# Early expert weights, another order of the down loads, and the final norm's row by products

**Profiler page.** The page is one execution under the profiler, slowest core; times in us unless marked ns, Lnnn a source line. Parts: engine busy times, 40 slices in busy tenths (PEclk is TensorE's granted clock), DMA queues, the critical chain, the costliest instruction groups (busy, mean ns, idle before and its releaser), DMA issues.

```text
span 688.3 us, 9022 instructions
## 1 busy us (share of the span) xinstructions
PE 624.1 (91%) x3573; PEld 385.4 (56%) x3573; DVE 298.3 (43%) x438; ACT 200.9 (29%) x382; POOL 105.0 (15%) x140
## 2 busy tenths in 40 slices
PE   1789999999999989999999999989999997788993
PEld 0257888876766767667886787534344432222331
DVE  5799879335316567334594746400000000000025
ACT  5378823333334113012003026032122211112312
POOL 6890000001001321001000001111111111110101
PEclk9999999999999999999999999999999999999997
DMA  9943031289755656774353569999999999999952
GB/s 363 426 184 111 29 123 31 95 292 378 258 201 221 211 196 255 281 270 160 135 231 135 232 244 380 368 403 423 418 422 419 420 421 418 421 422 419 346 218 91
DMA packets 30585, 190.55 MB, mean 277 GB/s; under 512 B 5849, under 2 KB 6493, under 8 KB 15312
## 3 DMA queue, kind: packets, MB, share of 16 engines
q1 hardware_dynamic: 21280, 168.94, 61.7%
q0 software_dynamic: 7968, 18.31, 7.5%
q10 hardware_dynamic: 1296, 2.73, 1.0%
HBM read 183.71 MB, written 16.40 MB: 291 GB/s over the span
## 4 chain that ended last, share of the span: by engine, by line
PE 72%; DMA 16%; DVE 4%; SPq 4%; issue 1%; ACT 1%; POOL 0%; DVEq 0%; ACTq 0%; POOLq 0%
PE bank L537 35%; PE bank L902 10%; PE bank L932 6%; DMA weights<-in_p_down 6%; DMA working<-in_p_down 5%; DMA weights<-in_p_ada 4%; PE bank L635 3%; PE bank L515 2%; PE bank L486 2%; DMA working<-in_p_ada 2%; PE bank L546 1%; PE bank L623 1%; SPq L1088 1%; SPq L1120 1%; PE bank L605 1%
## 5 line engine op out<-in xcount | busy, mean ns | idle before, releaser
L537 PE MATMUL bank<-parts,parts 128*128 128x512 f32 x1080 | 259.1, 398 | 3.7 <-DVE working L1759 2.0
L537 PEld LDWEIGHTS bank<-parts,parts 128*128 128x128 f32 x1080 | 200.3, 188 | 62.4 <-issue 13.5
L1963 DVE TENSOR_TENSOR working<-working,bank 128x256 f32<-128x256 f32 x16 | 6.7, 421 | 195.8 <-ACT working L1432 195.8
L902 PE MATMUL bank<-weights,working 128*64 128x512 f32 x320 | 71.0, 593 | 0.0
L932 PE MATMUL bank<-weights,working 128*64 128x512 f32 x176 | 45.3, 661 | 15.2 <-DMA weights<-in_p_down 11.2
L1655 DVE TENSOR_TENSOR parts<-weights,parts 128x4096 fp32r<-128x4096 f32 (+1 forms) x10 | 40.0, 3999 | 31.6 <-ACT parts L1248 31.5
L902 PEld LDWEIGHTS bank<-weights,working 128*64 128x64 f32 x320 | 25.0, 137 | 43.4 <-issue 43.4
L1451 ACT ACTIVATE working<-bank,working 128x512 f32<-128x512 f32 x32 | 20.4, 684 | 77.0 <-PE bank L932 77.0
L902 PE MATMUL bank<-working 128*64 128x512 f32 x192 | 42.7, 592 | 0.0
L932 PEld LDWEIGHTS bank<-weights,working 128*64 128x64 f32 x176 | 14.3, 150 | 38.9 <-issue 26.7
L1248 ACT CAST parts<-weights 128x4096 fp32r<-128x4096 f32 x9 | 32.6, 3622 | 5.5 <-DMA weights<-in_p_in 3.4
(11 more groups left out here) (303 smaller groups left out, 717.0 us busy)
## 6 DMA issues: line engine op xcount, KB each, us to landing
weights<-in_p_up SPq DMA_DIRECT2D x19, 2048.0 KB, 24.6
weights<-in_p_in SPq DMA_DIRECT2D x11, 2048.0 KB, 9.5
weights<-in_p_down SPq DMA_DIRECT2D x10, 2048.0 KB, 24.0
working<-in_p_up SPq DMA_DIRECT2D x8, 2048.0 KB, 24.0
working<-in_p_ada SPq DMA_DIRECT2D x12, 1024.0 KB, 6.5
working<-in_p_down SPq DMA_DIRECT2D x10, 1024.0 KB, 28.1
weights<-in_p_ada SPq DMA_DIRECT2D x4, 2048.0 KB, 18.9
working<-in_p_up SPq DMA_DIRECT2D x8, 1024.0 KB, 26.7
```

The costliest lines, as they stand in the source:

```text
L537: ins = mm(o[:, :], x[:, k, 128 * t:128 * t + 128], w[:, k, lo:lo + 512], start=k == 0 and n == 0, stop=k == kt - 1 and n == 2)
L902: ins = mm(ps[2 + u][64 * e:64 * e + 64, :], xgT[:, u, k, 64 * e:64 * e + 64], up_places[place][e][:, o_:o_ + 512], start=k == 0, stop=k = ...
```

**Old kernel.**

| what | before |
|---|---|
| median of three runs | 690.31 us (690.18 to 692.28) |
| the profiled execution, its time | 690.13 us |
| its span in the trace | 688.3 us |
| TensorE busy | 624.1 us (91%) |
| VectorE busy | 298.3 us (43%) |
| ScalarE busy | 200.9 us (29%) |
| read from HBM, written | 183.71 MB, 16.40 MB |
| chain that ended last | PE 72%, DMA 16%, DVE 4%, SPq 4% |

**Reference program.**

```python
n2 = modulate(rmsnorm(x, p['norm2']), sh2, sc2)
# hmoe: for each group gi of 8 experts, d = 1024, f = 256
h = silu(einsum('td,edf->tef', t, w1[gi])) * einsum('td,edf->tef', t, w3[gi])
out = out + einsum('tef,efd->td', h * gate[:, gi, :, None], w2[gi])
x = x + gt2[:, None, :] * out
y = rmsnorm(x, final_norm)
```

**Modification.** The order of SyncE's loads: half 6's second expert (1 MiB) and a quarter of pair 1's up weights (0.5 MiB) are loaded ahead of the first down weights; the spare place for the former lies elsewhere in memory, and some small tables were moved for it. From pair 6 on, a pair's down weights are issued ahead of the next up half. The router's weights are loaded behind the g1 products instead of early on. The final norm's row is no longer loaded as 128 copies of a row (0.5 MiB): its two halves are loaded as rows and spread over the partitions by two products and two copies on ScalarE. In the tail VectorE multiplies tile 0 by its norm before it gates tile 2.

```diff
-        late_spread = at(WR, 2, 128)
-        sq2 = at(B0 + 9216, 512)
+        sq2 = at(DEAD, 512)
-        spread = at(B0 + 9216 + D, 2, 128)
-        bdiag = at(B0 + 9216 + D + 256, 36)
+        spread = at(WR, 2, 128)
+        bdiag = at(DEAD + 512, 36)
-    up_places = [...] + [[at(WORDS - 2 * D, HALF), spare_up]]
+    up_places = [...] + [[at(WORDS - 2 * D, HALF), at(B0 + 9600, HALF)]]
...
 # TensorE, gate_row
-                j = hf if m == 1 else 2 + hf
+                j = 2 + hf if m == 2 else hf
...
-            pe.wait_ge(S["tables_in"], 48)
+            pe.wait_ge(S["bb_in"], 32)            # ahead of the router
...
                 if i == PAIRS - 2:
-                    pe.wait_ge(S["bb_in"], 32)
+                    pe.wait_ge(S["bb_in"], 80)
                     gate_row("g2", 2, 0, 0, 7)
                     gate_row("g2", 2, 0, 1, 4)
+                    gate_row("norm", 3, 0, 0, 3)
                 if i == PAIRS - 1:
                     gate_row("g2", 2, 1, 0, 7)
                     gate_row("g2", 2, 1, 1, 2)
+                    gate_row("norm", 3, 0, 1, 4)
+                if i == PAIRS - 1:
+                    copied(pe, ("norm", 0, 0))
                 up(i // 2, i % 2, i == 1)
+            copied(pe, ("norm", 0, 1))
...
 # SyncE
-                    sp.dma_start(wr, A["w_router"]).then_inc(S["tables_in"], 16)
+                    sp.dma_start(spread, A["c_spread"]).then_inc(S["tables_in"], 16)
...
             def first_up(u):
                 free_place(u * 2 * UP, (u + 1) * 2 * UP)
-                for h in range(2):
-                    up_half(2 * u + h)
+                up_half(2 * u)
+                if u == 0:
+                    up_half(1)
+                else:
+                    sp.dma_start(wup[:, 1, 0, 2048:3072], A["p_up"][1, :, 0, 2048:3072]).then_inc(S["up_place3"], 16)
+                    sp.dma_start(wup[:, 1, 1, 2048:4096], A["p_up"][1, :, 1, 2048:4096]).then_inc(S["up_place3"], 16)
...
             up_half(4)
             up_half(5)
+            up_half(6, 1)
+            sp.wait_ge(S["s0_out2"], 32)
+            sp.dma_start(wup[:, 1, 0, 3072:4096], A["p_up"][1, :, 0, 3072:4096]).then_inc(S["up_place3"], 16)
             first_down(0)
             first_up(0)
+            multiplied(sp, ("g1", 1, 1))
+            sp.dma_start(wr, A["w_router"]).then_inc(S["bb_in"], 16)
             first_up(1)
...
             multiplied(sp, "router")
-            sp.dma_start(late_spread, A["c_spread"]).then_inc(S["bb_in"], 16)
-            sp.wait_ge(S["tr_done"], 1)
-            up_half(6, 1)
+            sp.dma_start(spread, A["c_spread"]).then_inc(S["bb_in"], 16)
+            for hf in range(2):
+                row = A["final_norm"][512 * hf:512 * hf + 512].unsqueeze(0)
+                sp.dma_start(adab[32 * hf:32 * hf + 1, :], row).then_inc(S["bb_in"], 16)
             for q in range(PLACES, 2 * PAIRS - 1):
-                up_load(q)
+                if q % 2 == 1 or q < PLACES + 6:
+                    up_load(q)
                 if q % 2 == 0:
                     down_load((q - PLACES) // 2 + 3)
+                if q % 2 == 0 and q >= PLACES + 6:
+                    up_load(q)
...
-            sp.wait_ge(S["h_done"], PAIRS - 2)
-            sp.dma_start(fnorm, A["final_norm"].partition_broadcast(128)).then_inc(S["tables_in"], 16)
...
 # ScalarE
+            def norm_out(hf):
+                o = multiplied(act, ("norm", 0, hf))
+                act.wait_ge(S["h_done"], PAIRS - 2)
+                run(cp(fnorm[:, 512 * hf:512 * hf + 512], o[:, :]), frees=("norm", 0, hf))
             gate2_out(0, 0)
             gate2_out(0, 1)
+            norm_out(0)
...
             gate2_out(1, 1)
+            norm_out(1)
...
 # VectorE, the tail
             gated(1, 1)
+            normed(0, 0, D)
             gated(2, 0)
-            normed(0, 0, D)
             mean_square(1)
```

More of the change, by code:

```diff
@@ L107, in sem @@
             return ctx.enter_context(nc.semaphore(name))
-        WORDS = 53200
+        WORDS = 53208
         WEIGHTS = 24576
@@ L300, in build @@
         assert SELECTED + 128 <= B0 + 5383 and route.next <= B0 + 5904
-        moe = Region(B0 + 5904, B0 + 11640)
+        moe = Region(B0 + 5904, B0 + 9600)
         rows_in = [moe(D), rows2]
@@ L310, in build @@
         hT = moe(2, 128)
-        spare_up = moe(UP // 2)
         xgT = at(B0, 2, KD, 128)
@@ L328, in build @@
         up_places = [v[:, :, HALF * h:HALF * h + HALF] for v in (wup[:, 0], wup[:, 1], wup2) for h in range(2)]
-        up_places = [[v[:, 0], v[:, 1]] for v in up_places] + [[at(WORDS - 2 * D, HALF), spare_up]]
+        up_places = [[v[:, 0], v[:, 1]] for v in up_places] + [[at(WORDS - 2 * D, HALF), at(B0 + 9600, HALF)]]
         late_rows = [at(WORDS - 5 * D - 2 * UP + u * D, D) for u in range(2)]
@@ L337, in up_arrived @@
         def up_arrived(q):
-            return (q // PLACES + 1) * (32 if q % PLACES == PLACES - 1 else 16)
+            return (q // PLACES + 1) * (32 if q % PLACES == PLACES - 1 else 16) + (32 if q % PLACES == 3 else 0)
         UP_LOADS = 5
@@ L755, in gate_row @@
                 o = turn((name, v, hf), bank)
-                j = hf if m == 1 else 2 + hf
+                j = 2 + hf if m == 2 else hf
                 own = slice(32 * j, 32 * j + 32)
-                table, rows = (spread, modrow[own, 1, :]) if m == 1 else (late_spread, adab[own, :])
+                table, rows = (spread, modrow[own, 1, :]) if m == 1 else (spread, adab[own, :])
                 filled(mm(o[:, :], table[own, v, :], rows, start=True, stop=True), (name, v, hf))
-            pe.wait_ge(S["x2_in"], 16 * (T + 1))
+            pe.wait_ge(S["x2_in"], 16 * T)
+            pe.wait_ge(S["tables_in"], 48)
             for v in range(2):
@@ L892, in up @@
                             place = 2 * u + k // 4
-                            pe.wait_ge(S[f"up_place{place}"], 16 * (t - PAIRS // 2 + UP_LOADS + 1))
+                            pe.wait_ge(S[f"up_place{place}"], 16 * (t - PAIRS // 2 + UP_LOADS + 1 + (2 if place == 3 else 0)))
                         else:
@@ L1829, in _ @@
             split_panel(8)
-            dve.wait_ge(S["x2_in"], 16 * (T + 1))
+            dve.wait_ge(S["x2_in"], 16 * T)
             for v in range(2):
@@ L1990, in _ @@
                     copied(dve, ("g2", v, hf))
-            dve.wait_ge(S["tables_in"], 64)
+            for hf in range(2):
+                copied(dve, ("norm", 0, hf))
             def gated(t, hf):
@@ L2122, in _ @@
             multiplied(pool, ("ogT", KD - 1))
-            pool.dma_start(spread, A["c_spread"]).then_inc(S["x2_in"], 16)
             for n, t in enumerate(TILES):
```

**Effect.** Run time went down by 1.1%.

| what | before | after |
|---|---|---|
| median | 691.05 us (4 runs) | 682.92 us (682.40 to 683.84, 4 runs) |
| ratio after to before | | 0.9893, 95% interval 0.9869 to 0.9916 |
| span of the profiled execution | 688.3 us | 681.6 us |
| its mean granted clock | 0.979 | 0.990 |

A forecast was written before the change was run, and what follows sets the result against it. The prediction took the expert loop as bound by its transfers (15.0 us per pair against 12.45 us of matmuls); 3.7 + 3 + 1.3 - 0.5 = 7.5 us saved gave 683 us, range 679 to 688.

The forecast's parts named there:

- the order of the late loads: Expert loop: late down loads ahead of the up half multiplied after them; about 3 us of the 15.8 us of waits.
- the total of bytes stays: Late loads: a down weight lands 5.0 us sooner, the up half as much later, so only about 3 us counted.
- one wait, that for the last down weights: Expert loop: the last down-product wait, for a transfer from 613.80 to 645.85, stands on the chain setting the end.
- The early 1.5 MB: Expert weights loaded earlier, where DMA engines are busy 0.59 of the time; worth 3.7 us at the end of the loads.
- taken out of the saturated stretch: Expert loop's loads: the 1.57e6 bytes moved early leave the stretch running at 420 GB/s, giving 1.57/0.42 = 3.7 us.
- The tail: After the loop: VectorE's full normed row (1.30 us, at 677.04) moves into a wait for TensorE; 1.3 us less.
- The norm's row by products: Final norm's row: two small products and two copies cost an estimated 0.5 us; a 0.5 MB transfer behind the weights goes.
- way to a slower end: Late pairs: DMA engines run dry some 8 us and router waits about 2 us; near 693 us, chance of slower 0.06.

**Why the prediction was right, and which of its terms were not.**

The forecast was 683 us, and 682.92 us were measured. That the total held so closely is luck: two of its terms were off, in opposite directions, and cancelled.

**The main cause is the order of the late loads.** Before, the last transfer on the chain that set the end was the down weights of pair 14, landed at 645.85 us of the span; behind it stood a down product (3.65 us), the row products (1.06 us), the last up product (7.04 us), the last pair's hidden values and the last down product: 17.4 us. After, the last transfer on the chain is an up half of the last pair, landed at 644.80 us, with 13.0 us behind it; the down product and the row products run before it lands. With the order changed alone the kernel took 685.67 us, a ratio of 0.9916 to the kernel before, or 5.8 us (3.9 to 7.7); with the order alone put back in the changed kernel it took 689.63 us, a ratio of 0.9975. In the traces, from the start of the loop's first down product to the end of its last one, it took 212.0 us before, 208.0 us with the order changed alone and 206.5 us after.

The forecast gave the order about 3 us, arguing that the total of bytes stays. The argument is right of the landing, which moved by 1.05 us, and wrong of the end. The end is the latest, over all loads, of the landing plus TensorE's work that stands behind it. A swap changes the second part: less work stands behind the last landing that binds, 4.4 us less here. The waits for weights are no measure of it: their sum fell only from 15.8 to 13.9 us.

The forecast also named one wait, that for the last down weights, as the one that stood on the chain. It did, but it was not the only bound. With that one load put ahead the kernel took 690.33 us (ratio 0.9997): the down weight one pair earlier, landed at 629.96 us with 20.1 us of work between it and the last up product, bound only 0.47 us less. With the last two put ahead it was 687.14 us (0.9950). TensorE's wait at the last of these down products had been 0.63 us, of which 0.56 us stand there without any transfer; the 4.4 and 4.0 us that the list of waits gives as the longest stood at earlier pairs.

**The early 1.5 MB were forecast at 3.7 us and brought about 0.6 us, not separable from none.** With them alone put back to their old time the kernel took 685.49 us, a ratio of 0.9902, against 0.9893 of the whole change; 3.7 us would have been 0.9947, outside its interval of 0.9871 to 0.9933. The bytes did go ahead, into a stretch where the transfers were not busy, but all places for weights were full or being filled earlier then: until the first up product freed a place, at 444.5 us in both kernels, the transfers moved 1.44 MB less between 436 and 448 us than before. The step that failed is "taken out of the saturated stretch". Most of the bytes came out of the 12 us at the loop's start, where in the changed kernel the free places were the limit and not the DMA engines (busy 0.58, 0.87 and 0.65 of the time, against 1.01 from 456 us on). The intervals of the two ratios together leave anything from nothing to some 3 us for the early bytes, but not the full 3.7 us.

**The tail held.** VectorE's full normed row of 1.3 us moved from behind the gating of the last tile into a wait for TensorE of 1.16 us. Behind the loop 25.03 us became 23.82 us, 1.2 us less where 1.3 us were forecast. The traces of five further runs agree: 23.8 to 23.9 us with the new tail, 25.0 to 25.1 us with the old one. VectorE's timeline shows it, the wait of before (L1998 gates) and then the row of after (L2033 is the normed row, L2022 and L2023 gate):

```profile
675.59 0.69 DVE L1998 TENSOR_TENSOR weights<-bank,working 128x512 f32<-128x512 f32 x1 [1.16 <-PE bank L992]
```

```profile
668.25 0.69 DVE L2023 TENSOR_TENSOR working<-working,weights 128x512 f32<-128x512 f32 x1
668.98 1.28 DVE L2033 SCALAR_TENSOR_TENSOR weights<-working 128x1024 f32<-128x1024 f32 x1
670.30 0.69 DVE L2022 TENSOR_TENSOR weights<-bank,working 128x512 f32<-128x512 f32 x1
```

The row runs from 668.98 to 670.27 us with VectorE busy on both sides of it.

**The norm's row by products cost nothing that shows.** The final norm's row, no longer loaded 128 times but spread by two products and two copies, was forecast to cost 0.5 us. In the trace of after TensorE still waited 0.22 us for weights behind these products, at the last up product, so they lie in a wait. That the 0.5 MB load of the old row fell away was not tried by itself; it had come behind all weights.

**The forecast's way to a slower end did not come.** It was that the up loads, queued behind a wait for an older down product, would let the DMA engines run dry at the late pairs, and that the router would wait for its weights. No stretch without transfers shows at the late pairs: from 456 to 640 us both kernels moved 418 GB/s. The router's products began at 413.5 us before and at 413.4 us after.

**The granted clock was a tempting rival.** Before, down products that followed waits of 2.7 to 4.4 us took 5.1 to 5.35 us instead of 3.65 us, and the mean granted clock was 0.89 from 576 to 640 us, between its two levels of 1.2 and 2.4 GHz; after, it was 1.00 there. The Trainium skill, "TensorE: Matmul & The Clock Gate", section "HAM oscillation — how this bites in real kernels", tells of waits for transfers that let the clock fall and advises, for products with few rows, to restructure the loop so that TensorE stays warm. The trace agrees that the clock fell after such waits (0.89). But with the old order and idle products (nobody reads their results) in those waits the clock was 1.00 from 592 to 640 us, the down products took 3.65 us, and the loop ended at 663.10 us instead of 663.27 us: what the faster products saved became a longer wait for the next weights (2.31 us instead of 0.63 us for those of pair 14). The kernel as a whole took 694.88 us, 3.5 us more, from a pause behind the loop. This excludes the clock as what set the end in the old order; how much a held clock would add where the last loads are already swapped was not tried.

What stays open: how the loop's gain splits beyond the order's 4 to 6 us, that is, whether the early bytes bring nothing or a microsecond or two, and with it why the last landing on the chain came 1.05 us sooner at the same rate of 418 GB/s.

**What to carry to other kernels.**

Where transfers bind a loop, don't stop at when the last byte lands: write beside each of the last loads how much of the engine's work stands behind its landing, and issue first what has the most behind it; several loads may bind within half a microsecond of each other, so that moving one alone shows nothing. Bytes loaded earlier help only as far as there is a place for the loads that then move up: look for the moment at which all places are full and the DMA share falls. A faster clock ahead of a landing that binds only lengthened the wait for it here. When two traces are compared, measure from the same event, such as the loop's first product: one of these traces ran 2 us ahead from before the loop.

**What was not expected of the hardware.**

With 17 idle products of 0.86 us added to the loop, the loop ended at the same time, but TensorE stood still for 2.95 us behind the first product of the row sums with nothing in the trace that it waited for, and the kernel took 3.5 us more. No run separates a cause for this pause.

The length of a wait alone did not tell whether the clock fell. With the order changed alone, two up halves each stood behind a wait of 1.92 us; one took 3.65 us, as is usual, and the next but one 5.35 us. With the order put back in the changed kernel, a down product behind a wait of 2.73 us took 3.65 us. In the changed kernel waits of up to 1.77 us at such products left the clock at 1.00 from 576 to 640 us.
